# Down projections of two gated feed-forward layers by seven quadrant products instead of eight

## The diff under test

The down projection of a layer becomes a 2 by 2 product of quadrants: output features 0 to 511 and 512 to 1023 (a11 and a12 make the first, a21 and a22 the second), hidden tiles 0 to 10 and 11 to 21, and the two batches as the two columns. It is made with the same seven-product scheme as the up jobs: products P1, P5, P6, P2, P7, P3, P4, each of 11 steps that fill four banks with 12 matmuls; the two halves of the eight banks take turns. P6 goes on in the banks of P1 and P7 in those of P5, so their sums are in the banks. Each product is added to the one or two output quadrants that it belongs to, 32 additions of a bank per layer for 16.

Weight quadrants stay in SBUF, and GpSimd forms their sums there, during the down stage. The sums of hidden quadrants (T1 to T4) are formed by GpSimd from up job 12 on, one pair of hidden tiles (k, k + 11) a job, in two tiles of x that are read back later, and go to DRAM. A step loads one 128 by 512 hidden block. Inputs of the spatial-gating layer are prepared as their quadrants become final: 12 of 16 during the last two products.

```diff
-NSWEEP = 2
-NTILE = NSWEEP * FT
-GROUPS = tuple((4 * w + m, s) for w in range(NSWEEP) for s in range(NS) for m in range(4))
+KH = FT // 2
+DORDER = (P1, P5, P6, P2, P7, P3, P4)
+INTO = {P1: ((0, 1),), P5: ((0, 0), (4, 0)), P6: ((0, 0),), P2: ((0, 1),), P7: ((4, 0),), P3: ((0, 0),),
+        P4: ((4, 1),)}
+D_WEIGHT = {P1: "a11", P5: "a21", P6: "a21", P2: "a12", P7: "a11", P3: "a12", P4: "a22"}
+D_OPENS = {P1: True, P5: True, P6: False, P2: True, P7: False, P3: True, P4: False}
+NSTEP = len(DORDER) * KH
+DRING = 4
+BRING = 6
+EVICT = tuple((p, i, m + i, s) for p, o in enumerate(DORDER) for i in range(4) for m, s in INTO[o])
+NEVICT = len(EVICT)
+EV0 = tuple(4 * sum(len(INTO[o]) for o in DORDER[:p]) for p in range(len(DORDER) + 1))
+
+GROUPS = tuple((m + i, s) for m, s in ((0, 1), (4, 0), (0, 0), (4, 1)) for i in range(4))
+FINAL = NEVICT - len(GROUPS)
+NEXT = tuple(range(5 * KH + 4, 5 * KH + 12)) + tuple(range(6 * KH + 5, 6 * KH + 9))
+SUM_S3, SUM_S1, SUM_S2, SUM_S4, NSUM = 0, 1, 2 * KH, 3 * KH, 4 * KH
+T3, T1, T2, T4 = range(4)
+X_T = 6
...
+            ring = []
+            for q in range(DRING):
+                wh, at = place(f"down_wh{n}{q}", [P, S], F32R, d_at + (0, 8, 32, 40)[q] * KB)
+                wl, at = place(f"down_wl{n}{q}", [P, S], F32R, at)
+                hh, at = place(f"down_hh{n}{q}", [P, S], F32R, at)
+                hl, at = place(f"down_hl{n}{q}", [P, S], F32R, at)
+                ring.append(dict(wh=wh, wl=wl, hh=hh, hl=hl))
+            hin = [place(f"down_hid{n}{q}", [P, S], F32, d_at + (16 + 2 * q) * KB)[0] for q in range(BRING)]
+            a11_at = [d_at + 28 * KB, d_at + 30 * KB] + [u_at + 2 * k * KB for k in range(KH - 2)]
+            a21_at = [u_at + (18 + 2 * k) * KB for k in range(KH)]
+            a22_at = ([r_at + (16 + 2 * k) * KB for k in range(5)] + [d_at + (56 + 2 * k) * KB for k in range(4)]
+                      + [d_at + 52 * KB, d_at + 54 * KB])
+            a12_at = [r_at + 2 * k * KB for k in range(8)] + [r_at + (26 + 2 * k) * KB for k in range(3)]
+            a11, a21, a22, a12 = ([place(f"down_{name}{n}_{k}", [P, S], F32, where[k])[0] for k in range(KH)]
+                                  for name, where in (("a11", a11_at), ("a21", a21_at), ("a22", a22_at),
+                                                      ("a12", a12_at)))
...
         t1, u2 = rstd[:, 0], rstd[:, 1]
         hidden = nc.dram_tensor("hidden_kept", (NLAYER, FT, P, NS, S), F32).ap()
+        t_kept = nc.dram_tensor("t_kept", (NLAYER, KH, P, 4, S), F32).ap()
...
+            def pair_load(layer, k):
+
+                for m, j in ((0, k), (1, k + KH)):
+                    for s in range(NS):
+                        sp.wait_ge(h_st[s], 16 * (layer * NUP + j + 1))
+                    if m == 0 and k:
+                        sp.wait_ge(t_st, 16 * (layer * KH + k))
+                    sp.dma_start(x[:, X_T + m], hidden[layer, j]).then_inc(t_ld, 16)
+
+            def pair_store(layer, k):
+                sp.wait_ge(t_sum, (layer * KH + k + 1) * 4)
+                sp.dma_start(t_kept[layer, k], x[:, X_T:X_T + 2].rearrange("p m s n -> p (m s) n")).then_inc(t_st, 16)
+
+            def hidden_load(layer, t):
+                p, k = t // KH, t % KH
+                o = DORDER[p]
+                if o in (P1, P2, P3):
+                    j, s = {P1: (k, 1), P2: (k + KH, 1), P3: (k + KH, 0)}[o]
+                    sp.wait_ge(h_st[s], 16 * (layer * NUP + j + 1))
+                    src = hidden[layer, j, :, s]
...
+                    sp.wait_ge(t_st, 16 * (layer * KH + k + 1))
+                    src = t_kept[layer, k, :, {P5: T1, P6: T2, P7: T3, P4: T4}[o]]
+                if t >= BRING:
+                    sp.wait_ge(d_lo, weight_split(layer, t - BRING) + 1)
+                sp.dma_start(ffn_mem[layer]["hin"][t % BRING][:], src).then_inc(hin_ld[t % BRING], 16)
...
+            def first_loads(layer):
+                last_prod(layer, P2)
+                for k in range(2):
+                    weight_load(layer, "a11", k, a11_ld[k])
+                    hidden_load(layer, k)
+                hidden_load(layer, 2)
+                last_prod(layer, P6)
+                for k in range(2, KH - 1):
+                    weight_load(layer, "a11", k, a11_ld[k])
+                    if k + 1 < BRING:
+                        hidden_load(layer, k + 1)
+                last_prod(layer, P7)
+                weight_load(layer, "a11", KH - 1, a11_ld[KH - 1])
+
+            def down_loads(layer):
+                last_prod(layer, P4)
+                pairs = [(7 * k) // 5 for k in range(KH)]
+                for t in range(NSTEP - BRING):
+                    hidden_load(layer, t + BRING)
+                    if t in pairs:
+                        k = pairs.index(t)
+                        if k >= 4:
+                            sp.wait_ge(a2_ld[k % 4], 32 * turns(layer, k - 4, 4, KH))
+                        weight_load(layer, "a21", k, a2_ld[k % 4])
+                        weight_load(layer, "a22", k, a2_ld[k % 4])
+                    if t == 3:
+                        pair_load(layer, KH - 1)
+                    if t == KH + 1 - BRING + 5:
+                        pair_store(layer, KH - 1)
+                    if t == KH + 1 - BRING + 8:
+                        sp.wait_ge(t_st, 16 * (layer + 1) * KH)
+                        for m in range(X_T, KD):
+                            sp.dma_start(x[:, m].rearrange("p s n -> p (s n)"), x_kept[layer, m]).then_inc(x_back_t, 16)
+                    k = t - 18
+                    if 0 <= k < KH:
+                        if k >= 4:
+                            sp.wait_ge(a12_ld[k % 4], 16 * turns(layer, k - 4, 4, KH))
+                        weight_load(layer, "a12", k, a12_ld[k % 4])
...
                 for j in range(NUP):
-                    if j == NUP - 1:
-                        tile_load(layer, 0)
-                        tile_load(layer, 1)
                     if j:
                         store(layer, j - 1)
+                    if j == NUP - 1:
+                        first_loads(layer)
+                    if j > KH:
+                        pair_load(layer, j - 1 - KH)
                     if j + 2 < NUP:
                         raw_load(layer, j + 2)
+                    if j > KH:
+                        pair_store(layer, j - 1 - KH)
                     if j == PLAIN + 2:
                         sp.wait_ge(b_lo, NB * (layer + 1))
-                        for m in range(KD):
+                        for m in range(X_T):
                             sp.dma_start(x[:, m].rearrange("p s n -> p (s n)"), x_kept[layer, m]).then_inc(x_back, 16)
-                tile_load(layer, 2)
-                tile_load(layer, 3)
                 store(layer, NUP - 1)
-                for n in range(4, NTILE):
-                    tile_load(layer, n)
+                down_loads(layer)
...
-            def down_tile(layer, n, groups):
-                w, k, m = n // FT, n % FT, ffn_mem[layer]["tile"][n % 4]
-                h0, x0 = layer * NUP, layer * len(GROUPS)
-                pe.wait_ge(d_lo, (layer * NTILE + n) * 2 + 2)
-                for g in groups:
-                    i, s = g % 4, g // 4
-                    if n == 0 and i == 0:
-                        pe.wait_ge(hid, (h0 + NUP - 1 + s) * 2)
-                        pe.wait_ge(cv_done, (h0 + NUP - 1 + s) * 4)
-                    if n == FT:
-                        pe.wait_ge(x_add, x0 + g + 1)
-                    last = triple(bank[:, g], m["wh"][:, i * P:(i + 1) * P], m["wl"][:, i * P:(i + 1) * P],
-                                  m["hh"][:, s], m["hl"][:, s], k == 0, k == FT - 1)
-                    if k == FT - 1:
+            def down_step(layer, t):
+                p, k, m = t // KH, t % KH, ffn_mem[layer]["ring"][t % DRING]
+                o, h0 = DORDER[p], layer * NUP
+                pe.wait_ge(d_lo, weight_split(layer, t) + 1)
+                for i in range(4):
+                    if k == 0 and p < 2:
+                        if i == 0:
+                            pe.wait_ge(hid, (h0 + NUP - 1 + p) * 2)
+                            pe.wait_ge(cv_done, (h0 + NUP - 1 + p) * 4)
+                    elif k == 0:
+                        pe.wait_ge(x_add, layer * NEVICT + EV0[p - 2] + (i + 1) * len(INTO[DORDER[p - 2]]))
+                    last = triple(bank[:, 4 * (p % 2) + i], m["wh"][:, i * P:(i + 1) * P], m["wl"][:, i * P:(i + 1) * P],
+                                  m["hh"][:], m["hl"][:], D_OPENS[o] and k == 0, k == KH - 1)
+                    if k == KH - 1:
                         last.then_inc(d_mm, 1)
-                if k < FT - 1 and groups[-1] == 7:
+                if k < KH - 1:
                     last.then_inc(d_used, 1)
...
+                for t in range(NSTEP):
+                    down_step(layer, t)
...
+                def down_hi(t):
+
+                    p, k, r = t // KH, t % KH, mem["ring"][t % DRING]
```

(183 more changed lines are left out.)

17 lines of the change are left out of this document (7 added, 10 removed).

## The program it belongs to

```python
def conv_gated_ffn(h, w_up, conv_w, conv_b, w_down):
    a = h @ w_up
    ...
    gate, val = jnp.split(a, 2, axis=-1)
    return (jax.nn.silu(gate) * val) @ w_down
...
        x = x + conv_gated_ffn(rmsnorm(x, ffn_norm_g[i]), ffn_w_up[i], ffn_conv_w[i], ffn_conv_b[i], ffn_w_down[i])
```

## Baseline

| | before |
|---|---|
| median of 3 runs | 2022.57 us (2022.03 to 2022.84) |
| span of the profiled execution | 2021.2 us |
| TensorE (PE) busy | 1997.7 us, 99% |
| VectorE (DVE) busy | 1236.8 us, 61% |
| ScalarE (ACT) busy | 914.8 us, 45% |
| GpSimd (POOL) busy | 341.3 us, 17% |
| matmuls | 9316, of them 2112 in the down projections |
| DMA | 196.50 MB, mean 97 GB/s |

### Profiler output for the unedited kernel

One profiled execution on the slowest core, in us unless ns is written; L12 is line 12 of the kernel. 1 busy time (PEld: TensorE's weight loads), 2 busy tenths in 40 slices (PEclk: granted clock), 3 DMA queues, 4 the chain that ended last, 5 costly groups with the idle time before them and its releaser, 6 DMA issues.

```text
span 2021.2 us, 24656 instructions
## 1 busy us (share of the span) xinstructions
PE 1997.7 (99%) x9316; PEld 1648.4 (82%) x9316; DVE 1236.8 (61%) x1701; ACT 914.8 (45%) x1411; POOL 341.3 (17%) x238
## 2 busy tenths in 40 slices
PE   8999999999999999999999999999999999999999
PEld 8988667887888888888888888888788888888887
DVE  5288885599767777534535245449877777753433
ACT  6234666645555555333335623344554555532321
POOL 0022101252232232000102000224322222200000
PEclk9999999999999999999999999999999999999999
DMA  5121000512522322444444211142253233244445
GB/s 175 28 45 31 28 17 17 161 46 80 178 73 84 94 70 74 169 141 142 150 141 120 68 42 32 53 146 63 68 172 94 68 89 92 79 151 149 140 143 175
DMA packets 193647, 196.50 MB, mean 97 GB/s; under 512 B 32768, under 2 KB 147968, under 8 KB 193536
## 3 DMA queue, kind: packets, MB, share of 16 engines
q1 hardware_dynamic: 193392, 194.81, 31.0%
q10 hardware_dynamic: 144, 0.21, 0.0%
HBM read 159.33 MB, written 35.65 MB: 96 GB/s over the span
## 4 chain that ended last, share of the span: by engine, by line
PE 83%; issue 12%; DVE 4%; ACT 1%; POOL 0%; POOLq 0%; ACTq 0%; DVEq 0%
PE bank L797 21%; PE bank L799 21%; PE bank L798 21%; PE bank L553 4%; PE bank L555 4%; PE bank L554 4%; PE bank L655 1%; PE bank L657 1%; PE bank L656 1%; PE bank L738 1%; DVE bl L1466 1%; PE bank L719 1%; PE bank L706 1%; PE bank L935 1%; PE bank L708 0%
## 5 line engine op out<-in xcount | busy, mean ns | idle before, releaser
L797 PE MATMUL bank<-bh,spl 128*128 128x512 f32 x1064 | 415.0, 390 | 4.5 <-DVE spl L1466 4.3
L799 PE MATMUL bank<-bh,spl 128*128 128x512 f32 x1064 | 414.0, 389 | 0.0
L798 PE MATMUL bank<-bl,spl 128*128 128x512 f32 x1064 | 414.0, 389 | 0.0
L797 PE MATMUL bank<-hid_h,down_h 128*128 128x512 f32 x704 | 273.9, 389 | 0.0
L798 PE MATMUL bank<-hid_l,down_h 128*128 128x512 f32 x704 | 273.9, 389 | 0.0
L799 PE MATMUL bank<-hid_h,down_l 128*128 128x512 f32 x704 | 273.9, 389 | 0.0
L1466 DVE TENSOR_TENSOR hid_l<-hid_w,hid_h 128x1024 fp32r<-128x1024 f32 x88 | 107.8, 1225 | 269.5 <-ACT hid_h L1349 269.5
L797 PEld LDWEIGHTS bank<-bh,spl 128*128 128x128 f32 x1064 | 199.7, 188 | 49.9 <-issue 6.7
L799 PEld LDWEIGHTS bank<-bh,spl 128*128 128x128 f32 x1064 | 199.7, 188 | 41.4
L798 PEld LDWEIGHTS bank<-bl,spl 128*128 128x128 f32 x1064 | 199.7, 188 | 41.4
L1349 ACT ACTIVATE hid_h<-hid_w 128x1024 fp32r<-128x1024 f32 x88 | 93.2, 1059 | 297.8 <-DMA down_w<-w_down 297.8
(11 more groups left out here) (225 smaller groups left out, 3718.6 us busy)
## 6 DMA issues: line engine op xcount, KB each, us to landing
raw<-w_up SPq DMA_DIRECT2D x88, 512.0 KB, 5.5
hid_w<-hidden_kept SPq DMA_DIRECT2D x88, 512.0 KB, 3.5
hidden_kept<-hidden SPq DMA_DIRECT2D x88, 256.0 KB, 2.3
down_w<-w_down SPq DMA_DIRECT2D x88, 256.0 KB, 3.8
x_kept<-x SPq DMA_DIRECT2D x16, 512.0 KB, 6.4
x<-x_kept SPq DMA_DIRECT2D x16, 512.0 KB, 8.8
gws<-w_in SPq DMA_DIRECT2D x32, 256.0 KB, 3.1
qws<-w_qkv SPq DMA_DIRECT2D x24, 256.0 KB, 3.8
```

The costliest lines, as they stand in the source:

```text
L797: mm(out, wh, ah, start=first, stop=False, skip_group_check=True)
L798: mm(out, wh, al, start=False, stop=False, skip_group_check=True)
L799: return mm(out, wl, ah, start=False, stop=last, skip_group_check=True)
```

## Measured

Faster: a run takes 0.56% less time than it did.

| | before | after |
|---|---|---|
| median time, four runs each | 2022.49 us (2022.03 to 2022.84) | 2011.15 us (2010.83 to 2011.66) |
| ratio, 95% interval | | 0.9944 (0.993 to 0.9959) |
| span of the profiled execution | 2021.2 us | 2009.3 us |
| TensorE (PE) busy | 1997.7 us | 1954.9 us |
| VectorE (DVE) busy | 1236.8 us | 1406.7 us |

The kernel became faster by 11.3 us, or 0.6%. The 264 matmuls are gone, but of the 59.7 us forecast for them 48.4 us are missing. The windows of the profile after, one over most of the up stage of the first layer and one over each down stage, show where (start:end, length, busy time of each engine with its instructions, granted clock, DMA share, GB/s); they answer to the earlier trace rows.

What follows compares the result with a forecast made beforehand. TensorE was taken to bound the down stages, busy 239.0 of 239.0 us in the second. 2022.6 us less 59.7 for removed matmuls gave 1962.8, plus 2 for stage starts: 1965 us predicted, 8 times in 10 within 1959 to 1980.

Steps and rivals of the forecast that it cites:

- The matmuls that go: Down stages: 924 matmuls per layer for 1056, 132 fewer at 0.2263 us, 59.7 us for two layers, all on the path.
- that the added work lies beside the path: Down stages: added copies, subtractions, evictions and GpSimd sums fit beside TensorE's work; 16 more evictions cost VectorE 11 us a layer.
- two VectorE subtractions per step: Each down step: two subtractions at 0.684 us take VectorE 1.37 us, within the 2.72 us of 12 matmuls.
- GpSimd's 22 first sums: Start of the down stage: these sums last about 29 us, as long as the first product's 30 us.
- a look-ahead of six steps: Down stage: hidden loads run six steps ahead, 16 us, against 3.5 us to land.
- its way to a slower kernel: Down stage: in-order queue waits make each step wait 3.5 us, 270 us a layer for 239, about 2085 us; slower 0.03.
- the starts of stages: First down product: weights, hidden tiles and sums must arrive at some 230 GB/s; 2 us added as an estimate.
- the forecast's plain sum of 1962.8 us: Whole kernel: 2022.6 us less 59.7 us for the removed matmuls, before 2 us added for starts of stages.
- The up stage: Up jobs: GpSimd gets four sums each, 5.3 us; it is busy only 87.9 of 337.1 us there.

## Looking back

### Why the prediction was wrong

The forecast was 1965 us within 1959 to 1980, a gain of 59.7 us less 2; the measured time is 2011.15 us.

- **The matmuls that go: right.** 264 matmuls fewer at 0.2263 us are 59.7 us on the path. With GpSimd's weight sums cut to 8 of 512 columns and the loads reordered the kernel took 1967.9 us, 54.6 us under the kernel before, with all the new matmuls in place.
- **The step that failed: that the added work lies beside the path, with two VectorE subtractions per step at 0.684 us, 1.37 us of a 2.72 us step.** The price was read from a down stage in which GpSimd did nothing (busy 0.00 us in that window), and the change puts GpSimd's weight sums into that stage. Beside them a subtraction of two SBUF operands takes 1.70 us, a step 3.40 us on VectorE, and VectorE becomes the engine that sets the pace: from 850 to 910 us it is busy for 59.86 us, and TensorE has 211 matmuls where 265 fit. This is the main cause of the missing gain, about half of it: with the weight sums cut to 8 of 512 columns and nothing else changed the kernel took 1988.2 us, 23.0 us less, and on top of reordered loads the same cut gave 24.6 us. The sums' reads are what costs, as far as the runs tell: with fills of full width in place of the sums, on top of the reordered loads, the kernel took 1967.4 us, as with the narrow sums (1967.9 us); a fill is shorter than a sum, but a subtraction that overlapped two of them still took 0.68 us. The forecast had priced GpSimd's 22 first sums at 29 us, as long as the product beside them, and did not ask what they do to VectorE.
- **The second failed step: a look-ahead of six steps, 16 us, against 3.5 us for a load to land.** The look-ahead stands in the ring of buffers, not in the queue. In the one queue that issues all loads and stores, the store of hidden sum 9 waits from 823.6 to 839.3 us for a 9.5 us load and four GpSimd sums, and no hidden block is issued in that time. With the loads ahead of that store, and the first five ahead of an earlier store, the kernel took 1992.5 us, 18.7 us less. The forecast named the queue's in-order waits as its way to a slower kernel, but as a landing paid in every step (270 us a layer); it is one stop of 16 us a layer.
- **The first five loads of the down stage.** The forecast gave the starts of stages 2 us in all. These loads were issued from 813.86 us on, behind the store of a hidden tile; put ahead of it they go out from 808.14 us on. VectorE takes its work in program order, so it waited 4.18 and 2.10 us for the first down operands ahead of work that the last up job needed, and TensorE waited 4.1 us. With these loads alone put early the kernel took 2006.1 us, 5.1 us less; TensorE's waits behind them grew by 4.3 us in the first layer, to 15.6 us with a longest of 8.4 us.
- **What fits together.** Of the 48.4 us missing, the narrow sums and the reordered loads together give back 43.2 us. About 5 us stay against the forecast's plain sum of 1962.8 us, 2 of which it allowed. In that run TensorE still waits 4.5 us in four places for the subtraction of a hidden block; no run took these apart. That kernel leaves out most of the sums: of the kernels that do all the work the fastest took 1992.5 us, and no run shows how to form the sums without their price.
- **The up stage: right.** VectorE's subtractions are slower there too, with GpSimd's hidden sums beside them (those of summed weights went from a mean of 0.70 to 0.92 us, and VectorE's busy time from 243.65 to 261.63 us in some 337 us), but TensorE stayed busy for 336.7 us. Slower subtractions cost nothing there, where VectorE has room.

The Trainium skill's page "SBUF — State Buffer", section "Who interferes with whom", says that a VectorE instruction with two SBUF inputs contends with a GpSimd instruction that reads SBUF and not with one that only writes it. The runs agree on both: a subtraction takes 1.70 us beside a sum and 0.68 us beside a fill that stands in its place. The additions of a bank to x, with one operand in PSUM, stay at 0.68 us among the sums. The same page of the Trainium skill, section "Terms", calls the port pair that the two engines share exclusive and held for the full instruction. In the up stage of the kernel before a subtraction takes 0.69 us and a sum 1.29 us, 1.98 us if one had to end before the other began; the trace after has a pair every 1.70 us, so some 0.3 us overlap, and the measured 1.70 us is the number to reckon with.

### What to carry to other kernels

Price an instruction of VectorE with two SBUF operands by rows in which GpSimd works as it will after the change; a row beside an idle GpSimd is the wrong row, here by 2.5 times. Before elementwise work is moved to GpSimd, take the longer time for as many of VectorE's instructions as there are sums beside them, and set the step that comes out against that of the engine that paces the stage: with a sum for every subtraction the step was 3.40 us here against 2.72 us, while in the up stage the slower subtractions cost nothing. Where one queue issues all transfers, look for a store that waits on computed data in front of loads that wait for nothing: a ring six steps deep did not help behind it here.

### What was not expected of the hardware

A slow subtraction was already in the trace of the kernel before, in its first up jobs, where GpSimd works on whole operands:

```profile
424.37 4.62 POOL L2068 TENSOR_TENSOR x<-x 128x2048 f32<-128x2048 f32 x1 [4.72 <-DVE bl L1466]
424.74 0.74 DVE L1751 SCALAR_TENSOR_TENSOR hidden<-bank,vectors,hidden 128x511 f32<-128x511 f32 x1
...
426.97 2.56 DVE L1466 TENSOR_TENSOR spl<-raw,spl 128x512 fp32r<-128x512 f32 x1
```

The 128x512 subtraction that begins beside the 4.62 us sum takes 2.56 us and ends at 429.5 us, after the sum has ended at 429.0 us; the instruction with an operand in a bank, beside the same sum, takes 0.74 us.

Two waits of TensorE of some 4 us cost more than their length. After the 4.10 us wait in the last up job of the changed kernel, the first matmuls start 0.24 to 0.34 us apart, and those from 824.07 to 827.06 us are issued 0.43 us apart: the granted clock of this stretch is 0.50, the lower level (1.2 GHz), where the usual distance of 0.227 us is that of 2.4 GHz:

```profile
823.25 0.50 PE L902 MATMUL bank<-bh,spl 128*128 128x512 f32 x1 [4.10 <-DVE bank L1856]
...
824.07 0.63 PE L902 MATMUL bank<-bh,spl 128*128 128x512 f32 x1
824.50 0.63 PE L903 MATMUL bank<-bl,spl 128*128 128x512 f32 x1
...
827.48 0.40 PE L904 MATMUL bank<-bh,spl 128*128 128x512 f32 x1
```

Eight matmuls in 3.41 us (824.07 to 827.48 us) instead of 1.8 us: 1.6 us on top of the wait. The same happens at 848.8 to 850.9 us, again at a granted clock of 0.50, after a wait of 3.97 us.
